# Expert weights in longer runs: gate-up chunks loaded in pairs of 2 MB, down chunks in 8 KB runs, two loads under way

## What was changed

Two neighbouring gate-up chunks are fetched by one DMA of 2 MB in which partition p receives rows 2p and 2p + 1 of 256 rows, one run of 16 KB. A down load stays at 1 MB, and partition p receives rows 2p and 2p + 1 there too, one run of 8 KB where it was two of 4 KB. A load waits for the load two places ahead. Chunk 2q then holds the even features of block q of 256, and chunk 2q + 1 the odd ones. What multiplies these chunks is put in the same order: the transposes read every other column, and norm gain, router weights and gate-up biases are permuted when loaded or copied.

```diff
-QUEUE = 3
+QUEUE = 2
...
-        bias_rows = region(11, 1024, 512).rearrange("p (c n) -> p c n", c=4)
+        bias_rows = region(11, 1024, 512).rearrange("p (c n) -> p c n", c=2)
...
+        def every_other(ap, h):
+
+            return ap.rearrange("q (n h) -> q h n", h=2)[:, h, :]
...
+        LOADS = list(range(0, KD, 2)) + list(range(KD, SLOTS))
+        LOAD_OF = [j - j % 2 if j < KD else j for j in range(SLOTS)]
...
             def short_queue(i, j):
-
-
-                if j >= QUEUE:
-                    sp.wait_ge(arrived[j - QUEUE], i * 16 + 16)
+                n = LOADS.index(j)
+                if n >= QUEUE:
+                    sp.wait_ge(arrived[LOADS[n - QUEUE]], i * 16 + 16)
                 else:
-                    at = SLOTS + j - QUEUE
-                    sp.wait_ge(arrived[at], i * 16)
-
-            def expert_chunk(e, j):
+                    sp.wait_ge(arrived[LOADS[n - QUEUE]], i * 16)
+
+            def expert_load(e, j):
                 if j < KD:
-                    sp.dma_start(ring[:, j, :], gu_rows[bass.ds(e * D + j * P, P), :]).then_inc(arrived[j], 16)
+
+                    sp.dma_start(ring[:, j:j + 2, :].rearrange("p h n -> p (h n)"),
+                                 gu_rows[bass.ds(e * D + j * P, 2 * P), :]
+                                 .rearrange("(p h) n -> p (h n)", h=2)).then_inc(arrived[j], 16)
                 else:
-                    sp.dma_start(ring[:, j, :].rearrange("p (c n) -> p c n", c=2),
+                    sp.dma_start(ring[:, j, :],
                                  down_rows[bass.ds(e * FF + (j - KD) * 2 * P, 2 * P), :]
-                                 .rearrange("(c p) n -> p c n", p=P)).then_inc(arrived[j], 16)
-
+                                 .rearrange("(p c) n -> p (c n)", c=2)).then_inc(arrived[j], 16)
...
             with sp.Fori(1, E) as i:
-                for j in range(SLOTS):
+                for j in LOADS:
                     used(i - 1, j)
                     settle(sp)
                     short_queue(i, j)
-                    expert_chunk(i, j)
+                    expert_load(i, j)
...
-            act.dma_start(rows[KD + 2:2 * KD + 2, :], norm2_g.rearrange("l (k p) -> (l k) p", p=P)).then_inc(gains_in, 16)
+            act.dma_start(colT[:, KD + 2:2 * KD + 2].rearrange("p (q h) -> p q h", h=2),
+                          norm2_g.rearrange("l (q p h) -> p (l q) h", p=P, h=2)).then_inc(gains_in, 16)
...
                         for c in range(KD * b // P):
-                            at = slice(off + c * P, off + (c + 1) * P)
-                            last = nc.tensor.transpose(YD[:, at], xg[:, at], ident[:])
+                            pair = off + c // 2 * 2 * P
+                            last = nc.tensor.transpose(YD[:, off + c * P:off + (c + 1) * P],
+                                                       every_other(xg[:, pair:pair + 2 * P], c % 2), ident[:])
...
             def arrived_in(j, item):
-                pe.wait_ge(arrived[j], item * 16 + 16)
+                pe.wait_ge(arrived[LOAD_OF[j]], item * 16 + 16)
...
-                                if n_ == len(SIZES[size]) - 1:
-                                    last.then_inc({0: first_used, KD - 1: gu_ready}.get(j, chunk_used), 1)
+                                if n_ == len(SIZES[size]) - 1 and j % 2:
+                                    last.then_inc(gu_ready if j == KD - 1 else chunk_used, 1)
...
                             for c in range(0, w, P):
-                                last = nc.tensor.transpose(TT[:, at + c:at + c + P], src[:, o + c:o + c + P], ident[:])
+                                pair = o + c // (2 * P) * 2 * P
+                                last = nc.tensor.transpose(TT[:, at + c:at + c + P],
+                                                           every_other(src[:, pair:pair + 2 * P], c // P % 2), ident[:])
```

More of the change, by code:

```diff
@@ L290, in block_kernel @@
         yd_ready, y_ready, scattered = (sem(n) for n in ("yd_ready", "y_ready", "scattered"))
-        plan_taken, first_used = sem("plan_taken"), sem("first_used")
+        plan_taken = sem("plan_taken")
         weights_turned, wTe_ready, bd_in, bias_added, biased = (sem(n) for n in
@@ L329, in rows_left @@
             return load(eng, load(eng, b + XE_AT, E - 1) + N_AT, S) - load(eng, b + XB_AT, 3) * P
+        LOADS = list(range(0, KD, 2)) + list(range(KD, SLOTS))
+        LOAD_OF = [j - j % 2 if j < KD else j for j in range(SLOTS)]
+        assert DENSE % 2 == 0 and RAW == 6
         block = ctx.enter_context(nc.Block())
@@ L358, in used @@
             def used(i, j):
-                if j in (0, KD - 1, SLOTS - 1):
-                    sp.wait_ge({0: first_used, KD - 1: gu_ready, SLOTS - 1: yd_ready}[j], i + 1)
+                if j in (KD - 2, SLOTS - 1):
+                    sp.wait_ge(gu_ready if j < KD else yd_ready, i + 1)
                 else:
-                    sp.wait_ge(chunk_used, i * (SLOTS - 3) + (j if j < KD else j - 1))
+                    sp.wait_ge(chunk_used, i * (SLOTS - KD + KD // 2 - 2) + (j // 2 + 1 if j < KD else j - KD + KD // 2))
             def short_queue(i, j):
-                if j >= QUEUE:
-                    sp.wait_ge(arrived[j - QUEUE], i * 16 + 16)
-                else:
-                    at = SLOTS + j - QUEUE
-                    sp.wait_ge(arrived[at], i * 16)
-            def expert_chunk(e, j):
+                n = LOADS.index(j)
+                if n >= QUEUE:
+                    sp.wait_ge(arrived[LOADS[n - QUEUE]], i * 16 + 16)
+                else:
+                    sp.wait_ge(arrived[LOADS[n - QUEUE]], i * 16)
+            def expert_load(e, j):
                 if j < KD:
-                    sp.dma_start(ring[:, j, :], gu_rows[bass.ds(e * D + j * P, P), :]).then_inc(arrived[j], 16)
+                    sp.dma_start(ring[:, j:j + 2, :].rearrange("p h n -> p (h n)"),
+                                 gu_rows[bass.ds(e * D + j * P, 2 * P), :]
+                                 .rearrange("(p h) n -> p (h n)", h=2)).then_inc(arrived[j], 16)
                 else:
-                    sp.dma_start(ring[:, j, :].rearrange("p (c n) -> p c n", c=2),
+                    sp.dma_start(ring[:, j, :],
                                  down_rows[bass.ds(e * FF + (j - KD) * 2 * P, 2 * P), :]
-                                 .rearrange("(c p) n -> p c n", p=P)).then_inc(arrived[j], 16)
+                                 .rearrange("(p c) n -> p (c n)", c=2)).then_inc(arrived[j], 16)
             sp.wait_ge(unit_ready, O_BASE)
@@ L385, in _ @@
             for j in range(RAW + 4, SLOTS):
-                expert_chunk(0, j)
+                expert_load(0, j)
             for c in range(DENSE - RAW, DENSE):
                 through(c)
-                expert_chunk(0, slot(c))
+                if slot(c) % 2:
+                    expert_load(0, slot(c) - 1)
             sp.wait_ge(unit_ready, UNITS)
-            for j in range(RAW, RAW + 4):
-                expert_chunk(0, j)
+            for j in (6, 8, 9):
+                expert_load(0, j)
             for t in range(T):
@@ L410, in _ @@
                         short_queue(b + E, j)
-                        expert_chunk(e, j)
+                        expert_load(e, j)
                 with sp.Else():
@@ L469, in _ @@
             pool.dma_start(rb_all, router_b[0:1, :].to_broadcast([P, E])).then_inc(late_in, 16)
-            pool.dma_start(rw, router_w[0].rearrange("(k p) e -> p k e", p=P)).then_inc(late_in, 16)
+            pool.dma_start(rw.rearrange("p (q h) e -> p q (h e)", h=2),
+                           router_w[0].rearrange("(q p h) e -> p q (h e)", p=P, h=2)).then_inc(late_in, 16)
             pool.wait_ge(unit_ready, O_BASE)
@@ L580, in _ @@
                     act.dma_start(rows[r:r + 1, half * DH:(half + 1) * DH], g[0:1, :]).then_inc(gains_in, 16)
-            act.dma_start(rows[KD + 2:2 * KD + 2, :], norm2_g.rearrange("l (k p) -> (l k) p", p=P)).then_inc(gains_in, 16)
+            act.dma_start(colT[:, KD + 2:2 * KD + 2].rearrange("p (q h) -> p q h", h=2),
+                          norm2_g.rearrange("l (q p h) -> p (l q) h", p=P, h=2)).then_inc(gains_in, 16)
             act.dma_start(sgw_rows, sg_w[0].rearrange("g t s -> t g s")).then_inc(sgw_in, 16)
             act.dma_start(rel_in[0:H, :], rel_bias[0]).then_inc(rel_in_s, 16)
-            act.dma_start(bias_rows[:, 0:4, :], b_gate_up.rearrange("l e (m p) -> (l e m) p", p=P)
-                          .rearrange("(c r) p -> r c p", r=P)).then_inc(bias_in, 16)
+            act.dma_start(bias_rows, b_gate_up.rearrange("l e (m n) -> (l e m) n", n=2 * P)
+                          .rearrange("(c r) n -> r c n", r=P)).then_inc(bias_in, 16)
             for u in range(2):
@@ L616, in _ @@
                     act.wait_ge(bias_turned, 1)
-                    nc.scalar.activation(bguT[:], TT[:, 0:512], ACT.Copy).then_inc(bias_ready, 1)
+                    nc.scalar.activation(bguT[:].rearrange("p (c r h) -> p c h r", c=2, h=2),
```

(14 more changed lines are left out.)

## What the kernel has to compute

```python
def expert_block(args):
    xb, e = args
    gu = xb @ w_gate_up[e] + b_gate_up[e]          # (rows,1024) @ (1024,2048)
    return clamped_swiglu(gu) @ w_down[e] + b_down[e]   # (rows,1024) @ (1024,1024)
...
h2 = rms_norm(x, norm2_g[l]).reshape(B * S, D)
x = x + moe(h2, router_w[l], router_b[l], w_gate_up[l], b_gate_up[l],
            w_down[l], b_down[l]).reshape(B, S, D)
```

## Baseline

| what | us |
|---|---|
| median of three runs | 1637.77 (1637.38 to 1638.71) |
| span of the profiled execution (its only time on record) | 1638.5 |
| TensorE matmuls busy | 1428.1 (87%) |
| VectorE busy | 482.4 (29%) |
| share of the DMA queue with the weights in 16 engines' span | 68.9% |
| chain that ended last: TensorE, DMA | 54%, 37% |
| mean granted TensorE clock | 0.934 |
| weight loads waiting for the gathered rows, 700 to 1600 us (TensorE, L1457) | 19.6 in 8 waits |

### One profiled run, no edit

One profiled execution on the slowest core, in us unless ns is written; L12 is line 12 of the kernel. 1 busy time (PEld: TensorE's weight loads), 2 busy tenths in 40 slices (PEclk: granted clock), 3 DMA queues, 4 the chain that ended last, 5 costly groups with the idle time before them and its releaser, 6 DMA issues.

```text
span 1638.5 us, 24267 instructions
## 1 busy us (share of the span) xinstructions
PE 1428.1 (87%) x7992; PEld 710.6 (43%) x7993; DVE 482.4 (29%) x1346; ACT 236.5 (14%) x399; POOL 133.7 (8%) x142
## 2 busy tenths in 40 slices
PE   5999999999598799898999879979986887999965
PEld 5997555669333233343433323323332222334421
DVE  6634333333431322222222132132222112122221
ACT  3432444231200000000000000000000000000000
POOL 2000000000001001101001100100110010001010
PEclk8999999999799999999999989998997898999987
DMA  9320020236479999989788999999999999998770
GB/s 289 104 91 26 20 91 8 80 115 246 168 266 397 404 412 400 354 322 369 304 310 337 397 413 413 403 408 412 409 404 413 413 404 412 413 334 327 272 284 17
DMA packets 112906, 477.49 MB, mean 291 GB/s; under 512 B 8680, under 2 KB 33416, under 8 KB 79064
## 3 DMA queue, kind: packets, MB, share of 16 engines
q1 hardware_dynamic: 100064, 446.72, 68.9%
q0 software_dynamic: 11664, 29.51, 6.8%
q10 hardware_dynamic: 1128, 0.57, 0.1%
HBM read 461.68 MB, written 15.09 MB: 291 GB/s over the span
## 4 chain that ended last, share of the span: by engine, by line
PE 54%; DMA 37%; DVE 4%; issue 3%; ACT 0%; DVEq 0%; SPq 0%; POOLq 0%; POOL 0%; ACTq 0%
DMA ring<-in_w_gate_up_dram 25%; PE PJ L1473 19%; DMA ring<-in_w_down_dram 10%; PE SBK L1473 10%; PE PJ L1265 8%; PE PJ L1307 7%; PE PJ L1316 3%; DMA work<-h_rows,plan_i 2%; PE SBK L1346 1%; PE TT L1365 1%; PE TT L1510 1%; PE TT L1356 1%; DVE work L1132 0%; DVE work L1134 0%; PE TT L1578 0%
## 5 line engine op out<-in xcount | busy, mean ns | idle before, releaser
L1473 PE MATMUL PJ<-ring,work 128*64 128x512 f32 (+2 forms) x3264 | 638.2, 546 | 86.0 <-DMA ring<-in_w_gate_up_dram 76.1
L1473 PEld LDWEIGHTS PJ<-ring,work 128*64 128x64 f32 (+2 forms) x3264 | 213.9, 136 | 458.2 <-issue 360.5
L1473 PE MATMUL SBK<-ring,work 128*64 128x512 f32 (+2 forms) x1632 | 304.9, 531 | 4.2 <-DVE work L1141 4.0
L1473 PEld LDWEIGHTS SBK<-ring,work 128*64 128x64 f32 (+2 forms) x1632 | 108.9, 136 | 204.4 <-issue 186.6
L1103 DVE COPY work<-PJ 128x256 f32<-128x256 f32 (+1 forms) x66 | 29.5, 488 | 416.3 <-PE PJ L1473 416.3
L499 POOL DMA_INDIRECT out_dram<-work,plan_i x42 | 66.6, 1585 | 1007.2 <-issue 651.8
L710 ACT ACTIVATE work<-PJ 128x256 f32<-128x256 f32 (+1 forms) x66 | 25.4, 436 | 539.5 <-PE PJ L1473 539.5
L1030 DVE TENSOR_REDUCE plan_w<-SBK 128x2 f32<-128x6 f32 x34 | 5.6, 164 | 323.6 <-PE SBK L1446 323.6
L728 ACT ACTIVATE work<-SBK,plan_w 128x512 f32<-128x512 f32 (+2 forms) x42 | 27.7, 680 | 399.8 <-PE SBK L1473 399.8
L1510 PE MATMUL TT<-ident,work 128*128 128x128 f32 x332 | 52.0, 305 | 31.4 <-DVE work L1134 26.7
L1265 PE MATMUL PJ<-w_hi,hT_hi 128*128 128x256 f32 x256 | 73.7, 288 | 0.0
(11 more groups left out here) (226 smaller groups left out, 1282.2 us busy)
## 6 DMA issues: line engine op xcount, KB each, us to landing
ring<-in_w_gate_up_dram SPq DMA_DIRECT2D x264, 1024.0 KB, 7.3
ring<-in_w_down_dram SPq DMA_DIRECT2D x132, 1024.0 KB, 7.6
raw<-in_w_in_dram SPq DMA_DIRECT2D x18, 1024.0 KB, 10.5
raw<-in_w_out_dram SPq DMA_DIRECT2D x4, 1024.0 KB, 7.1
work<-in_x_dram SPq DMA_DIRECT2D x4, 512.0 KB, 5.0
raw<-in_w_branch_b_dram SPq DMA_DIRECT2D x2, 1024.0 KB, 4.9
work<-rel_rows POOLq DMA_DIRECT2D x8, 256.0 KB, 3.5
raw<-in_w_branch_a_dram SPq DMA_DIRECT2D x2, 1024.0 KB, 5.2
```

The lines of the kernel that those rows point to most:

```text
L1473: ins = mm(dst[j * b:(j + 1) * b, off + col:off + col + n], lhs[:, off + c * P + j_in * b:off + c * P + (j_in + 1) * b], w[:, j * W + col: ...
```

## Expected

Loads were taken to bind about half of the expert part and TensorE the rest. 1637.8 - 9.5 (longer runs) + 4.9 (pair waits) + 1 (thinner queue, gathers) = 1634 us, 8 times in 10 between 1614 and 1656 us.

## Measured

The edit cost 3.6% of the run time.

The changed kernel takes 1695.27 us (median of 4, 1691.02 to 1702.65) against 1637.92 us: ratio 1.0356, 95% interval 1.0334 to 1.0378. It is 57 us slower, where 3.8 us faster was forecast.

The account below looks back on a forecast made before the run.

Parts of the forecast that it names:

- the thinner queue of the down loads and the sharing of the DMA engines with the gathers: In the down loads, 2 MB under way in place of 3 MB, and gathers beside 2 MB pairs: 1 us net for both.
- strongest way to be slower: Two down loads under way leave DMA engines unfilled: 0.4 us gap at each of four, 29 us over 18.2 experts, 1663 us.
- The gain from longer runs: Where loads bind: 0.26 us an expert from down runs, 0.26 us from gate-up runs, 9.5 us less in all.
- the 18.2 experts' worth of time in the two stretches: Load-bound chain from 490.89 to 573.71 and 896.81 to 1396.59 us, 582.6 us at 31.98 us an expert.
- Waiting for a pair instead of a chunk: At the end of each load stretch TensorE also waits for chunk 1, 2.4 us later, twice: 4.9 us.
- Strided transposes: Transposes reading every other column cost nothing, since only their addresses change.
- nothing is won where TensorE binds: In the stretches outside the load-bound ones TensorE keeps its work, so no time is gained there.

## Afterwards

### Why the prediction was wrong

**The main cause: two loads under way are too few in the down loads.** With three under way there and nothing else changed, the changed kernel fell from 1.0356 to 1.0203 of the time before, and with 8 KB runs from 1.0289 to 1.0094: 25 and 32 us. The kernel before with two loads of 1 MB under way, and no other edit, took 1701.13 us against 1636.82 us. The traces show the place. An expert whose loads bind took 33.94 us on average in place of 32.17 us. Around the down loads of one with two scatters the core moved 324 GB/s in place of 388, and 392 with three loads under way. Five experts with one scatter each took 33.25 us apiece with two under way and 31.38 us with three.

The prediction put the thinner queue of the down loads and the sharing of the DMA engines with the gathers together at 1 us, and this is the step that failed: with three loads under way there and gate-up runs of 8 KB the time fell from 1.0356 to 1.0094 of the time before, by 43 us. It had named idle DMA engines in the down loads as its strongest way to be slower, with a gap of 1.6 us an expert and 1663 us. The mechanism was the right one. The size rested on no row; the gap was 1.9 us in the five experts with one scatter, and the 1.77 us between the averages is what was left of a larger one after the gain of the longer runs.

Why two are too few was not measured engine by engine. In the kernel before with two under way, two gate-up loads alone pass in 5.04 us, so these come through almost whole; beside and behind a scatter and a gather two loads took 7.7 us, and the busy share of the DMA engines went from 1.03 to 0.89 and 0.81 in the pieces that follow. Over the whole second stretch it read 0.96 there and 0.98 in the changed kernel, against 1.02 before. There the loss is not tied to the down loads, as its gate-up loads have 2 MB under way too: around the down loads of the same 96-row expert it moved 386 GB/s, and 363 over the whole stretch. That the engines do not finish their shares together, so that some stand idle until the slowest lets the next load go, fits this but is argued. At the 408 GB/s of before, 2 MB last an estimated 5.1 us, and the shortest landing of a ring load in that trace is 4.7 us; by this estimate a load that a scatter or a gather holds up by more than some 0.4 us leaves the engines short. The Trainium skill, page DMA: Bandwidth & Descriptors, section Anatomy of one DMA — SWDGE (gpsimd) path, puts a fixed cost of about 2 us on a DMA issued from GpSimd, beside its bytes. By that figure a load of 1 MB would take an estimated 4.4 us from issue to landing; these loads are issued by SyncE, and their 4.7 us is near it.

**The second cause: 16 KB runs hold up the gathers.** The prediction named the sharing of the DMA engines with the pairs, but in the same 1 us. Two gathers that the chain runs through took 13.18 and 11.90 us before, 16.41 and 16.84 us after, and 10.65 and 12.49 us with the same 2 MB loads and the same depth in runs of 8 KB (a kernel whose products pair features with other rows' weights, at the same work). TensorE's waits for gathers rose from 25.3 us to 47.5 us with the change and were 20.4 us with 8 KB runs. With three under way the first of these gathers took 20.31 us beside 16 KB runs and 13.95 us beside 8 KB runs. In time, less what they gain, the longer runs cost 11 us with two loads under way and 18 us with three. The Trainium skill, page DMA: Bandwidth & Descriptors, section Queues, rings and completion order, says that each DMA engine goes round robin between the queues and switches only between packets. By that rule a gather's packet waits longer behind a longer one, and the trace agrees as far as it goes: 94154 packets with 8 KB runs became 77259 with 16 KB runs, about one less for each of the 132 x 128 pairs of runs joined, and the gathers took longer.

**The gain from longer runs was real and well sized.** Forecast: 0.26 us an expert from the down runs, as much again from the gate-up runs, where loads bind. Measured: 31.98 us an expert before, 31.67 us with the down runs longer and gate-up still in 1 MB loads, three under way (0.31 us), and 31.66 against 31.36 us for 8 and 16 KB gate-up runs with three under way in the down loads (0.30 us). Over the 18.2 experts' worth of time in the two stretches that is an estimated 11 us, against the 9.5 us forecast. In the changed kernel it was buried by the starved down loads.

**Waiting for a pair instead of a chunk** was put at 4.9 us. With both causes removed the kernel with pairs is still 0.94% above the time before, and the one with 1 MB loads 0.04%: 15 us for the pairs. What of that is waiting for chunk 1, what the larger loads ahead of each gather, and what the 4 MB under way, stays open; TensorE waited 64.2 us for gate-up loads and 47.4 us for gathers there, against 56.1 and 40.2 us with 1 MB loads.

**Strided transposes** were taken to cost nothing. Their weight loads went from a median of 141 ns to 209 ns, and the two groups of transposes from 52.0 + 29.2 = 81.2 to 56.5 + 31.3 = 87.8 us of matmul time. So the term was 6.6 us of TensorE's time and not nothing. The kernel with the permutation and 1 MB loads of 8 KB runs took 1637.27 us against 1636.82 us, where its faster down loads alone are worth an estimated 5.6 us (0.31 us in each of 18.2 experts). What used these up was not separated: its transposes were as slow, and TensorE waited 40.2 us for gathers in place of 25.3 us.

**That nothing is won where TensorE binds** held, but nothing was kept either: 6.9 us were lost between the two stretches of loads, from 573.71 to 866.68 us before, in a part where the chain goes through the gathers.

### What to carry to other kernels

The loads under way have to keep the DMA engines busy through whatever else uses them meanwhile. Count them in bytes at the smallest load of the sequence (here they fell from 3 MB to 2 MB in the down loads), and look at the DMA share and the GB/s exactly where those loads are issued, in the same piece of work in both traces. Longer runs made this stream 1 to 2% faster and the gathers beside it slower, so before lengthening them look whether the chain runs through gathers. When a change couples several edits, cross them in a square: here the part with a gain (0.6 us an expert) and the parts with a loss were in different edits.

### What the runs showed of the hardware

- With 16 KB runs in the stream the same gathers took 16.41 and 16.84 us, with 8 KB runs 10.65 and 12.49 us, at the same load size and depth.
- Run length from 4 to 8 KB for a third of the bytes, and from 8 to 16 KB for the other two thirds, gave 0.31 and 0.30 us in 32 us.
- Around the down loads of a 96-row expert, with its two scatters and a gather, the changed kernel moved 324 GB/s with two loads of 1 MB under way and 392 GB/s with three.
- Without scatter and gather beside them, two loads of 1 MB passed in 5.04 us with two under way, against 7.46 us for three with three under way.
- TensorE's weight load of a 128x128 float32 tile took 209 ns at the median when every other column was read, 141 ns when all were; the matmul beside it 284 ns and 273 ns.

The weight loads of the transposes of the gathered rows, before and then after (duration ns min/median/max):

```profile
L1457 PEld LDWEIGHTS SBK<-ident,work x166: 137/141/232, 442.3 to 1586.6; 128*128 128x128 f32 x166
```

```profile
L1474 PEld LDWEIGHTS SBK<-ident,work x166: 193/209/230, 440.8 to 1637.0; 128*128 128x128 f32 x166
```
